# Suffix sums from two f32r halves, and the local attention's query norm as a factor on its scores

### Which function is being tuned?

```python
HEAD_DIM, SB_HEADS, SWA_HEADS, SWA_KV_HEADS, WINDOW, BLOCK = 64, 8, 8, 2, 128, 128

def stick_breaking_attention(q, k, v):       # 8 heads, keys s < t
    for blk in range(S // BLOCK):
        ...
        z = jnp.einsum('bqhd,bshd->bhqs', qb, kb) * scale
        strict = s_idx < t_idx
        log_keep = jnp.where(strict, -jax.nn.softplus(z), 0.0)
        tail = lax.cumsum(log_keep, axis=3, reverse=True) - log_keep
        w = jnp.where(strict, jnp.exp(jax.nn.log_sigmoid(z) + tail), 0.0)
        outs.append(jnp.einsum('bhqs,bshd->bqhd', w.astype(v.dtype), vb))

def first_block(x, ...):
    for l in range(2):
        h = rms_norm(x, mix_norm_g[l])
        proj = h @ w_in[l]
        ...
        q = apply_rope(rms_norm(to_heads(sw_q, SWA_HEADS), q_norm_g[l]), cos, sin)
        k = apply_rope(rms_norm(to_heads(sw_k, SWA_KV_HEADS), k_norm_g[l]), cos, sin)
        v = to_heads(sw_v, SWA_KV_HEADS)
        # scores q.k * scale, window of 128 keys, softmax with a sink, times v
        y_swa = sliding_window_sink_attention(q, k, v, sinks[l]) @ w_branch_swa[l]
        ...
```

### What does the change do?

The suffix sums and the masks become products of f32r operands. The triangular, all-ones, identity and mask matrices are copied to f32r once a layer. The softplus is split into an upper half, rounded by ScalarE (`split_high`), and a rest that VectorE makes by subtraction (`split_low`); each suffix product is made twice, once for each half. The four queries' chunks are no longer normalised: their sums of squares come as one number per token and head (`query_sums`, 4 small products a chunk), the weights of the norm are multiplied into the rotation matrix and into the cosine term, and the reciprocal root multiplies the scores where the mask is added. The keys are handled as before, but rotated last. The buffers are laid out anew.

```diff
+            q_rs, rot_q = sb("swa_q_rs", [P, TB, SWH]), sb("swa_rot_q", [P, P])
...
+            ident_r, strict_r, suffix_r, ones_r = (in_halves(n, [P, P]) for n in ("ident_r", "strict_r", "neg_suffix_r", "neg_ones_r"))
...
+            q_sum_ps = self.ps[:, 7, 0:TB * SWH].rearrange("p (b h) -> p b h", b=TB)
...
+            turning = (2, 3, 4, 5, 0, 1)
@@ -576,13 +592,24 @@
 
                 def head_sums(i):
                     pe.wait_ge(squared, i + 1)
-                    if i >= 4:
-                        pe.wait_ge(x_mean, 2)
                     pe.matmul(self.ps[:, 2 + i, :], self.c("headsum"), sq[:, i % 2], start=True, stop=True).then_inc(summed, 1)
 
+                def query_sums(i):
+                    pe.wait_ge(squared, i + 1)
+                    pe.wait_ge(x_mean, 2)
+                    c = order[i]
+                    for b in range(TB):
+                        mm = pe.matmul(q_sum_ps[:, b, 2 * c:2 * c + 2], sq[:, i % 2, b * P:(b + 1) * P], self.c("headsum")[:, 0:P:HD], start=True, stop=True)
+                    mm.then_inc(summed, 1)
+
+
                 def rotate(i):
-                    pe.wait_ge(normed, i + 1)
-                    pe.matmul(self.ps[:, 2 + i, :], self.c("rot"), x[:, order[i], :], start=True, stop=True).then_inc(turned_q, 1)
+                    if i < 2:
+                        pe.wait_ge(normed, i + 1)
+                    else:
+                        pe.wait_ge(scaled, 1)
+                        pe.wait_ge(q_mean, 1)
+                    pe.matmul(self.ps[:, 2 + i, :], self.c("rot") if i < 2 else rot_q[:], x[:, order[i], :], start=True, stop=True).then_inc(turned_q, 1)
 
 
                 def band_scores(i):
@@ -618,6 +645,7 @@
 
                 def scores(i):
                     if i == 0:
+                        pe.wait_ge(rounded, 4)
                         pe.wait_ge(s_taken, 2 * SWH)
                         pe.wait_ge(t_taken, SWH)
                         pe.wait_ge(ow_taken, SWH // 2)
@@ -629,16 +657,17 @@
                                       self.qk[rows(h), i, b * P:S], start=b < 3, stop=False, skip_group_check=True)
                     for h in (2 * i, 2 * i + 1):
                         for b in range(TB):
-                            mm = pe.matmul(z_ps(h)[:, SOFF[b]:SOFF[b] + P], self.c("ident"), self.c("strict"), start=False, stop=True, skip_group_check=True)
+                            mm = pe.matmul(z_ps(h)[:, SOFF[b]:SOFF[b] + P], ident_r[:], strict_r[:], start=False, stop=True, skip_group_check=True)
                         mm.then_inc(z_ready, 1)
 
                 def suffix_sums(h):
-                    pe.wait_ge(sp_ready, h + 1)
+                    pe.wait_ge(sp_low, h + 1)
                     for b in range(TB):
                         for j in range(b, TB):
                             a = SOFF[b] + P * (j - b)
-                            mm = pe.matmul(z_ps(h)[:, a:a + STRIP[j]], self.c("neg_suffix") if j == b else self.c("neg_ones"),
-                                           sp_[:, h % 2, SOFF[j]:SOFF[j] + STRIP[j]], start=False, stop=j == TB - 1, skip_group_check=True)
+                            for part in (sp_hi, sp_lo):
+                                mm = pe.matmul(z_ps(h)[:, a:a + STRIP[j]], suffix_r[:] if j == b else ones_r[:], part[:, h % 2, SOFF[j]:SOFF[j] + STRIP[j]],
+                                               start=False, stop=j == TB - 1, skip_group_check=True)
                     mm.then_inc(r_ready, 1)
 
                 def values(i):
@@ -653,13 +682,18 @@
 
                 for i in range(6):
                     dense(i)
-                for i in range(3):
-                    head_sums(2 * i)
-                    head_sums(2 * i + 1)
-                    dense(6 + i)
+                head_sums(0)
+                head_sums(1)
+                dense(6)
+                query_sums(2)
+                query_sums(3)
+                dense(7)
+                query_sums(4)
+                query_sums(5)
+                dense(8)
                 dense(9)
-                for i in range(6):
-                    dense(10 + i)
+                for n, i in enumerate(turning):
+                    dense(10 + n)
                     rotate(i)
                 dense(16)
                 band_scores(0)
@@ -739,17 +773,22 @@
                 def logs(h):
                     act.wait_ge(z_ready, h + 1)
                     if h >= 2:
-                        act.wait_ge(r_ready, h - 1)
+                        act.wait_ge(sp_low, h - 1)
                     act.activation(sp_[:, h % 2], z_ps(h), ACT.Abs).then_inc(absd, 1)
                     act.wait_ge(absd, h + 1)
                     act.activation(sp_[:, h % 2], sp_[:, h % 2], ACT.Exp, scale=-1.0).then_inc(z_expd, 1)
                     act.wait_ge(z_expd, h + 1)
                     act.activation(sp_[:, h % 2], sp_[:, h % 2], ACT.Ln, bias=1.0).then_inc(logd, 1)
 
+
+                def split_high(h):
+                    act.wait_ge(sp_ready, h + 1)
+                    if h >= 2:
+                        act.wait_ge(ob_ready, h // 2)
+                    act.activation(sp_hi[:, h % 2], sp_[:, h % 2], ACT.Copy).then_inc(sp_high, 1)
+
                 def weights(h):
                     act.wait_ge(r_ready, h + 1)
-                    if h >= 2:
-                        act.wait_ge(ob_ready, h // 2)
                     act.activation(w[:, h % 2], z_ps(h), ACT.Exp).then_inc(w_ready, 1)
 
                 def take_values(c):
@@ -759,21 +798,27 @@
                 for i, a in enumerate((x_rs, t_rs)):
                     act.wait_ge(x_mean, i + 1)
                     act.activation(a[:], a[:], ACT.Sqrt).then_inc(x_root, 1)
-                act.activation(gq[:], gain_q, ACT.Copy, scale=HD ** -0.5).then_inc(scaled, 1)
+                act.activation(rot_q[:], self.c("rot"), ACT.Copy, scale=gain_q).then_inc(scaled, 1)
+                for to, name in ((ident_r, "ident"), (strict_r, "strict"), (suffix_r, "neg_suffix"), (ones_r, "neg_ones")):
+                    act.activation(to[:], self.c(name), ACT.Copy).then_inc(rounded, 1)
                 dense(0)
                 dense(1)
                 square(0)
                 square(1)
                 for i in range(2, 6):
                     dense(i)
-                for i in range(2):
-                    square(2 + 2 * i)
-                    square(3 + 2 * i)
-                    dense(6 + i)
+                square(2)
+                square(3)
+                root_of(0)
+                root_of(1)
+                dense(6)
+                square(4)
+                square(5)
+                dense(7)
                 dense(8)
+                act.wait_ge(q_mean, 1)
+                act.activation(q_rs[:], q_rs[:], ACT.Sqrt).then_inc(q_root, 1)
                 dense(9)
-                for i in range(6):
-                    root_of(i)
                 for i in range(10, 17):
                     dense(i)
                 act.preload_act_table_set(EXP_LN)
@@ -793,6 +838,8 @@
                 logs(0)
                 logs(1)
                 for i in range(SBH // 2):
+                    split_high(2 * i)
+                    split_high(2 * i + 1)
                     if i >= 1:
                         take_values(i - 1)
                     dense(beside(i)[0])
@@ -826,30 +873,38 @@
 
                 def mean_of(i):
                     dve.wait_ge(summed, i + 1)
-                    if i >= 4:
-                        dve.wait_ge(normed, i - 3)
                     dve.tensor_scalar(rs[:, i % 4], self.ps[:, 2 + i, :], 1.0 / HD, EPS, ALU.mult, ALU.add).then_inc(mean, 1)
 
                 def scale_by(i):
                     dve.wait_ge(root, i + 1)
                     dve.reciprocal(rs[:, i % 4], rs[:, i % 4]).then_inc(inverse, 1)
                     dve.wait_ge(inverse, i + 1)
-                    if i == 0:
-                        dve.wait_ge(scaled, 1)
                     c = order[i]
-                    g = gq[:] if c < 4 else gain_k
-                    dve.scalar_tensor_tensor(x[:, c, :], x[:, c, :], g, rs[:, i % 4], ALU.mult, ALU.mult).then_inc(normed, 1)
-
-                def rope(i):
+                    dve.scalar_tensor_tensor(x[:, c, :], x[:, c, :], gain_k, rs[:, i % 4], ALU.mult, ALU.mult).then_inc(normed, 1)
+
+
+                def query_mean():
+                    dve.wait_ge(summed, 6)
+                    dve.tensor_scalar(q_rs[:], q_sum_ps, 1.0, HD * EPS, ALU.mult, ALU.add).then_inc(q_mean, 1)
+
+                def query_factor():
+                    dve.wait_ge(q_root, 1)
+                    dve.reciprocal(q_rs[:], q_rs[:]).then_inc(q_ready, 1)
+
+                def rope(n):
+                    i = turning[n]
                     c = order[i]
-                    dve.wait_ge(turned_q, i + 1)
-                    if i >= 2:
-                        dve.wait_ge(roped, i - 1)
```

(69 more changed lines are left out.)

### What does the profiler show before the change?

The page is one execution under the profiler, slowest core; times in us unless marked ns, Lnnn a source line. Parts: engine busy times, 40 slices in busy tenths (PEclk is TensorE's granted clock), DMA queues, the critical chain, the costliest instruction groups (busy, mean ns, idle before and its releaser), DMA issues. The chain is left out here.

```text
span 2948.1 us, 34780 instructions
## 1 busy us (share of the span) xinstructions
PE 2692.4 (91%) x14205; PEld 2109.6 (72%) x14205; DVE 1543.8 (52%) x2162; ACT 967.8 (33%) x1349; POOL 333.3 (11%) x193
## 2 busy tenths in 40 slices
PE   6899999999998999999998898999997788997975
PEld 5777688888876777888886787888775755685542
DVE  4672356544637523555544763565645488455413
ACT  3243433222322534322222332333531178430001
POOL 0000004422400000044421000000100000001110
PEclk8999999999989999999999998999998799898998
DMA  4211124443412111244443132233423120148996
GB/s 130 70 60 44 58 86 129 132 142 117 122 59 69 58 43 55 91 140 137 135 129 100 57 91 80 96 91 103 129 77 130 61 87 2 60 168 320 418 419 273
DMA packets 274792, 351.27 MB, mean 119 GB/s; under 512 B 55108, under 2 KB 251972, under 8 KB 261956
## 3 DMA queue, kind: packets, MB, share of 16 engines
q1 hardware_dynamic: 266084, 327.97, 33.1%
q0 software_dynamic: 8448, 20.98, 2.0%
q10 hardware_dynamic: 96, 0.02, 0.0%
HBM read 332.13 MB, written 25.17 MB: 121 GB/s over the span
## 5 line engine op out<-in xcount | busy, mean ns | idle before, releaser
L199 PE MATMUL ps<-h_hi,w_hi 128*128 128x512 f32 x1760 | 709.4, 403 | 60.4 <-DVE room L823 21.3
L200 PE MATMUL ps<-h_lo,w_hi 128*128 128x512 f32 x1760 | 695.6, 395 | 0.0
L201 PE MATMUL ps<-h_hi,w_lo 128*128 128x512 f32 x1760 | 695.6, 395 | 0.0
L176 ACT ACTIVATE w_hi<-w_raw 128x2048 fp32r<-128x2048 f32 (+1 forms) x170 | 322.3, 1896 | 875.2 <-PE ps L201 867.1
L181 DVE TENSOR_TENSOR w_lo<-w_raw,w_hi 128x2048 fp32r<-128x2048 f32 (+1 forms) x170 | 435.9, 2564 | 253.6 <-ACT w_hi L176 253.6
L199 PEld LDWEIGHTS ps<-h_hi,w_hi 128*128 128x128 f32 x1760 | 337.6, 192 | 144.7 <-issue 72.5
L201 PEld LDWEIGHTS ps<-h_hi,w_lo 128*128 128x128 f32 x1760 | 336.3, 191 | 72.6
L200 PEld LDWEIGHTS ps<-h_lo,w_hi 128*128 128x128 f32 x1760 | 337.6, 192 | 70.1 <-issue 1.9
L201 PE MATMUL ps<-merged_hi,w_lo 128*128 128x512 f32 x640 | 252.8, 395 | 0.0
L199 PE MATMUL ps<-merged_hi,w_hi 128*128 128x512 f32 x640 | 252.8, 395 | 0.0
L200 PE MATMUL ps<-merged_lo,w_hi 128*128 128x512 f32 x640 | 252.8, 395 | 0.0
(11 more groups left out here) (456 smaller groups left out, 3767.9 us busy)
## 6 DMA issues: line engine op xcount, KB each, us to landing
w_raw<-in_w_in SPq DMA_DIRECT2D x284, 256.0 KB, 3.7
w_raw<-in_w_up SPq DMA_DIRECT2D x128, 256.0 KB, 3.6
w_raw<-in_w_down SPq DMA_DIRECT2D x128, 256.0 KB, 3.6
room<-in_w_ada SPq DMA_DIRECT2D x96, 256.0 KB, 5.9
expert_over_h<-in_w_exp_down SPq DMA_DIRECT2D x10, 1024.0 KB, 26.0
w_raw<-in_w_out SPq DMA_DIRECT2D x32, 256.0 KB, 3.5
spilled<-projected POOLq DMA_DIRECT2D x32, 256.0 KB, 2.5
w_raw<-in_w_ssm_out SPq DMA_DIRECT2D x32, 256.0 KB, 3.6
```

Of the source, the lines that this page charges most:

```text
L176: act.activation(self.hi[:, q, :, 0:cols], raw[:, q, :, 0:cols], ACT.Copy).then_inc(self.hi_ready, 1)
L199: pe.matmul(out, w[0], x[0], start=start, stop=False)
L200: pe.matmul(out, w[0], x[1], start=False, stop=False)
L201: return pe.matmul(out, w[1], x[0], start=False, stop=stop)
```

### What were the times without the change?

| what | us |
| --- | --- |
| median of 3 runs | 2950.47 |
| the profiled execution | 2949.88 |
| its span | 2948.1 |
| TensorE busy (products) | 2692.4, 91% |
| VectorE busy | 1543.8, 52% |
| ScalarE busy | 967.8, 33% |
| mixing stage, layer 1: TensorE's waits, 80 to 230 us: for a VectorE eviction (L823) | 10.7 in 2 waits, longest 10.2 |
| the same stretch: for softmax weights (L876) before the transposes (L604) | 4.8 in 2 waits, longest 3.3 |
| means of the six chunks, VectorE (L831), 128x512 | 0.69 each |
| scaling by the norm, VectorE (L841), 128x512 | 0.75 each |
| local softmax, adding the mask, VectorE (L861 and L862), 128x256 and 128x768 | 0.42 and 0.95 |
| masks of a pair of heads, TensorE (L632), 16 instructions | 262.01 to 263.99 |
| value products of a pair (L650), 16 instructions | 263.99 to 266.29 |
| a dense half tile after them, 24 products | 266.29 to 271.88 |
| next dense product after 20 instructions of suffix sums (L640) that began at 271.88 | 276.13 |
| split of a weight tile, second half, VectorE (L181), 128x2048 | 2.29 |

### Faster or slower?

New time over old: 0.9959, so close to no change.

The changed kernel takes 2939.45 us (median of 6 runs, 2937.87 to 2941.61), the kernel before 2951.43 us on the same chip. The ratio is 0.9959, 95% interval 0.9948 to 0.997. It is faster, but by 12 us and not by 30, and outside the stated range of 2908 to 2937 us.

What follows compares the result with a forecast made beforehand. TensorE was taken to bound the kernel; 12.6 - 2 + 5.4 = 16 us a layer, 32 in all, less 3 for clock, gave 2921 us from 2950, 8 times in 10 between 2908 and 2937.

Steps and rivals of the forecast that it cites:

- the slow products behind it: TensorE's twelve products after the norm's wait, 0.43 us apart instead of 0.23, would speed up, saving 2.4 us a layer.
- clock lost after new waits: Allowance for TensorE running slower after the newly made waits: 3 us taken off the whole gain.
- The norm's wait: In the norm, TensorE's 10.17 us wait for an eviction by the backlogged VectorE should go, in each layer.
- The softmax in four pieces: Local softmax multiplies in four pieces of about 0.42 us instead of 0.42 + 0.95, costing 2 us a layer.
- The norm's part: In the norm, 12.6 us a layer of wait and slow products go, less 2 us a layer in the local softmax.
- the suffix part: Stick-breaking stage: 12 us from sums and 4.4 from masks, less 11 of new waits, nets 5.4 us a layer.
- The products of the suffix sums: Suffix sums as f32r products take 2.7 us a head instead of 4.25, saving 12 us a layer.
- the masks of a pair: Mask products in the stick-breaking stage save 1.1 us a pair, 4.4 us a layer.
- The new waits: TensorE waits ahead of the suffix sums, 4.5 us in the first pair and 2.2 in three others: 11 us a layer.
- The chain from the scores to the split softplus: Work ahead of the suffix sums, 7.6 us plus 1.3 for rounding and 1.4 for subtraction; sums start 10.5 us after scores.
- TensorE's arrival: TensorE reaches the suffix sums some 8.3 us after the scores are ready.
- The forecast slower case: VectorE's backlog is only moved, the norm's 25 us do not come, and eight new waits slow the clock: about 2962 us.

### Why was the prediction wrong, although its waits and its products were right?

**What it forecast.** 2921 us, from 2950: 12.6 us a layer for a wait of 10.2 us and the slow products behind it, 2 us given back in the local softmax, 5.4 us a layer net for the suffix sums, less 3 us in all for clock lost after new waits. Measured: 2939.45 us.

**The main cause: the queries' thin sums let TensorE's clock fall.** The change makes the sums of squares of the four queries' chunks by four products of two columns a chunk in place of one of 512, and the prediction gave that no term at all. This is the step that failed. Their own price was indeed small, 1.62 to 1.76 us for a pair of chunks where the wide sums took 1.37. But behind the first pair the granted clock fell from 1.00 to 0.50, for 17 us in layer 1 and 14 in layer 2. With a wide product put back beside each chunk's thin ones the clock stayed at 1.00, and the work from there on showed what the fall costs: a narrow half tile (48 products of 128 columns) 9.0 and 8.3 us in place of 5.4, the second sums 3.4 in place of 1.6, the dense work behind them 20.0 and 19.2 in place of 17.4, so 8.0 + 6.5 = 14.5 us over the two layers (13.0 in a second trace of the changed kernel). With three quarters of the thin products left out, and no wide one added, the clock stayed up too: up to the local attention's first scores the two layers took 19.6 us less, 4.8 of them work left out and 14.8 the clock. That kernel took 2921.7 us. That this is the forecast time is an accident, since it also makes 4.8 us less of sums. TensorE's records show it busy throughout, before and during the fall, so the profile's busy share did not warn of it.

The Trainium skill, "TensorE: Matmul & The Clock Gate", section "HAM oscillation — how this bites in real kernels", tells of the clock falling after idle gaps between bursts of products. The waits of 4.6 us here agree with that: the sums behind them took 5.17 and 4.23 us, and 2.83 with the wait filled. The fall behind the thin sums was measured without a gap in the records.

**The norm's wait: right.** The forecast was that TensorE's wait of 10.2 us for VectorE, and 2.4 us of slow products behind it, would go. VectorE has two reciprocals of 3.35 us to work off in place of six, and the wait of 10.17 us is gone in both layers. The slow products behind it cost 2.2 us in layer 1 but only 1.2 in layer 2 (8.10 and 7.02 us for a half tile of 5.87), where the forecast had 2.4. Waits of 1.67 us for the first rotation and some 0.7 us around the second went as well, and were not in the forecast. The softmax in four pieces cost 3.2 us in both layers, forecast 4; 1.4 of them are scores at half clock behind a wait of 2.28 us in layer 2. The norm's part came to 11.6 us by the traces, where 21.2 had been forecast; with the suffix part undone the kernel took 2943.2 us, so 8.4 by the medians, which hold the longer end of the program too.

**The products of the suffix sums: right.** They take 2.71 us a head for 2.7 forecast, from 4.25; the masks of a pair 0.94 to 1.04 from 1.81 to 1.98. The Trainium skill, "FP8 and Floating Point Precision", section "TensorE Precision Notes", says that a true FP32 product takes four passes through the array. The trace agrees: 2560 columns in 4.25 us are 1.66 ns a column, against 227 / 512 = 0.44 ns for a wide f32r product.

**The new waits: right in length, too small in what they do to the clock.** TensorE waits 4.6 us ahead of the first head and 2.2 ahead of three others, 11.2 us a layer for 11 forecast. (The chain from the scores to the split softplus was added up a little high: 7.6, 1.3 and 1.4 are 10.3 us, where the forecast had 10.5, and the trace has 10.2 to 10.3 from the end of the masks to the first sum. TensorE's arrival was put as much too late, at 8.3 us, so the wait came out right.) The clock at half rate behind them cost 4.2 us in layer 1 (5.17 and 4.37 us of sums in place of 2.83 each, 0.3 in the dense tile) and 1.4 in layer 2, close to twice the 3 us that the forecast took off. With the first wait filled by products that nobody reads, the sums behind it took 2.83 us in both layers, and the kernel 2936.5 us, 3.0 less by the medians. From the kernel before to the changed one the suffix part is worth nothing in layer 1 (133.63 to 133.75 us) and 5.0 us in layer 2; 2.2 of those are scores that ran at half clock in the kernel before. With the suffix part alone undone the stage takes 133.6 us in both layers, so beside the norm's part it is worth 2.6 us over both.

**The end of the program: not foreseen, and not explained.** All behind layer 2, which the change doesn't touch, takes 1796.7 us in place of 1792.6. It is no scatter: two traces of the kernel before show 1792.6 and 1792.4, two of the changed kernel 1796.7 and 1797.1, and the four variants of it 1796.3 to 1798.3. The lead at the experts' last waits is still whole (16.2 us); it is lost where the last eight loads of 512 KB come in. VectorE uses the first pair 5.5 and 6.2 us after the issue in the kernel before, and 11.0 to 12.6 us after in the others, though the eight together move at about the same rate. With the suffix part undone it is so too (12.6 us), so it comes with the norm's part, the new buffers or the changed program as such; which of them was not tried.

**The forecast slower case** (the backlog only moved, 2962 us) did not occur: the backlog is gone.

The shortfall of 17.0 us, by the traces: 9.6 us in the norm's part, 2.9 in the suffix part, 4.1 at the end and 0.4 ahead of layer 1. The first is the clock's 14.5 us less 4.9 that the forecast had not counted on the good side.

### What carries over to other kernels?

Before replacing a wide product by many thin ones, look at what stands around them: amid 128-column products, 32 thin instructions a layer, 3.3 us at full clock, cost 6.5 to 8 us a layer through the clock, and a share of busy time of 100% doesn't show it; the granted clock by stretches of 4 us does. A wide product beside them held the clock and cost 3.7 us a layer, less than the fall; by the whole kernel's time that gain could not be told from the scatter. A wait that is newly made ahead of TensorE should be priced with the slow products behind it. Some places where the clock is low differ from trace to trace, so what one edit gives back is read from its own stretch, and not from the total alone.

### What did the runs show of the hardware?

- The granted clock fell from 1.00 to 0.50 with TensorE's records without a gap, 1.4 to 2.2 us behind 16 instructions of two columns amid 128-column f32r products, and came back only after 14 to 17 us, when products of 256 columns were running; with 512-column f32 products beside them it stayed at 1.00, and so it did with 4 instructions of 32 columns in place of the 16.
- A thin instruction is not cheaper than one of 128 columns: 16 f32 instructions of two columns, each product with its own 128x128 operand, took 1.76 us, 0.11 us each, as far apart as the f32r products of 128 columns around them.
- In a repeat of the same program most falls to half clock come at the same places (first sums 5.17 and 5.18 us in layer 1, 4.23 and 4.21 in layer 2), but not all: the local attention's second scores of layer 1 took 1.93 us in one trace and 3.41 in the other. A change upstream of a few us shifts them too: the sums behind layer 2's second wait took 2.82 us in the changed kernel and 4.37 with the wide products put back.
- The first of the last eight loads became usable 5.5 to 6.2 us after its issue in one program and 11.0 to 12.6 us in programs that differ only far ahead of it; the cause stays open.
